# Padding the weight slots of a two-block layer: 64 bytes ahead, 192 behind

## What was changed

A pad of 16 float32 (64 bytes of each partition) is allocated ahead of the two weight slots, and one of 48 float32 (192 bytes) behind them. Nothing reads or writes the pads. All tiles of the large products then begin at 192 modulo 256 bytes.

```diff
         self.sb("right_tiles_at_64_bytes", [P, 8], side="right")
+        self.sb("left_weights_at_64_bytes", [P, 16])
         self.raw = self.sb("weights_raw", [P, 2, WK * P])
         self.parts = self.sb("weights_parts", [P, 2, 2, WK * P], F32R)
+        self.sb("left_tiles_at_256_bytes", [P, 48])
```

## The program it belongs to

```python
# first block
proj = h @ w_in                              # feeds four mixers (delta rule, two attentions, gated linear)
for i in range(4):
    gate = sigmoid(h @ w_gate[i] + b_gate[i])
    merged = merged + gate * (branches[i] @ w_branch_up[i])
x = x + rms_norm(merged @ w_out, norm_mix_post)
u = relu(rms_norm(x, norm_mlp_pre) @ w_mlp_in)
x = x + rms_norm((u * u) @ w_mlp_out, norm_mlp_post)
# second block
proj = h @ w_in_2                            # 11 slots of 512 channels: scan, convolutions, pooling
...
x = x + gate * (cat @ w_out_2)
return rms_norm(x, final_g)
```

## Baseline

| | |
|---|---|
| time, median of three runs | 2666.74 us (2665.34 to 2667.59) |
| the profiled execution's own time | 2665.41 us |
| its span in the trace | 2663.6 us, 34901 instructions |
| TensorE matmuls (PE) | 2583.7 us busy, 97% of the span, 14284 |
| TensorE weight loads (PEld) | 2048.4 us, 77%, overlapping the matmuls |
| VectorE (DVE) | 1642.5 us, 62% |
| ScalarE (ACT) | 1142.7 us, 43% |
| granted TensorE clock, mean | 0.994 of full speed |
| DMA | 289.77 MB moved, mean 109 GB/s |

### Profiler output for the unedited kernel

How to read it: one execution, slowest core, us unless ns; L and a number is a source line. 1 busy time by engine, 2 the same in 40 slices (tenths; PEclk the granted TensorE clock), 3 DMA queues, 4 the chain that set the end, 5 groups by cost and what they waited for, 6 DMA issues and landing times.

```text
span 2663.6 us, 34901 instructions
## 1 busy us (share of the span) xinstructions
PE 2583.7 (97%) x14284; PEld 2048.4 (77%) x14284; DVE 1642.5 (62%) x2140; ACT 1142.7 (43%) x1688; POOL 161.8 (6%) x290
## 2 busy tenths in 40 slices
PE   7999999999999999999999999999999999999999
PEld 6877777666877766778888888888876788888777
DVE  4365443534344355975987777765567899963854
ACT  5472222343433445543545465344578722233131
POOL 0112210000100000100112100000000000000000
PEclk9999999999999999999999999999999999999999
DMA  4423321110323211661344479763211111113251
GB/s 171 141 58 67 57 50 60 56 45 20 115 70 108 67 39 64 227 221 56 125 152 156 152 252 313 268 217 119 76 40 60 63 57 56 56 49 132 93 174 48
DMA packets 104591, 289.77 MB, mean 109 GB/s; under 512 B 11248, under 2 KB 16144, under 8 KB 104432
## 3 DMA queue, kind: packets, MB, share of 16 engines
q1 hardware_dynamic: 81136, 208.02, 23.2%
q0 software_dynamic: 23296, 79.51, 9.4%
HBM read 225.56 MB, written 61.93 MB: 108 GB/s over the span
## 4 chain that ended last, share of the span: by engine, by line
PE 42%; DVE 6%; ACT 2%; DMA 1%; issue 1%; DVEq 0%; SPq 0%; ACTq 0%
PE psum L319 17%; PE psum L3601 16%; PE psum L3897 3%; PE psum L5276 3%; PE psum L368 1%; DVE lru_convolved L4475 1%; DMA weights_raw_second<-in_w_mlp_back 1%; PE psum L384 0%; DVE pool_arena L5003 0%; PE psum L3955 0%; DMA weights_raw<-in_gain_rows 0%; DVE lru_gated_input L4486 0%; PE psum L4352 0%; DVE weights_parts L286 0%; PE psum L4558 0%
## 5 line engine op out<-in xcount | busy, mean ns | idle before, releaser
L319 PE MATMUL psum<-mixer_in,weights_parts 128*128 128x512 f32 x2016 | 469.6, 394 | 2.1 <-DVE weights_parts L286 2.1
L319 PEld LDWEIGHTS psum<-mixer_in,weights_parts 128*128 128x128 f32 x2016 | 378.2, 188 | 94.2 <-issue 9.7
L514 PE MATMUL psum<-hidden,weights_parts 128*128 128x512 f32 x1536 | 404.9, 410 | 9.5 <-ACT early_gate L537 8.6
L514 PEld LDWEIGHTS psum<-hidden,weights_parts 128*128 128x128 f32 x1536 | 283.5, 191 | 85.0 <-issue 19.2
L3601 PE MATMUL psum<-mixer_in,weights_parts 128*128 128x512 f32 x1104 | 255.5, 391 | 0.0
L286 DVE TENSOR_TENSOR weights_parts<-weights_raw,weights_parts 128x1024 fp32r<-128x1024 f32 (+2 forms) x110 | 107.4, 976 | 237.3 <-ACT weights_parts L268 237.2
L319 PE MATMUL psum<-hidden,weights_parts 128*128 128x512 f32 x1104 | 253.5, 391 | 0.0
L3601 PE MATMUL psum<-mlp_in,weights_parts 128*128 128x512 f32 x1080 | 250.9, 392 | 0.9 <-DVE weights_parts L3451 0.7
L319 PEld LDWEIGHTS psum<-hidden,weights_parts 128*128 128x128 f32 x1104 | 207.3, 188 | 45.5 <-issue 0.2
L3601 PEld LDWEIGHTS psum<-mixer_in,weights_parts 128*128 128x128 f32 x1104 | 207.3, 188 | 45.3
L3601 PEld LDWEIGHTS psum<-mlp_in,weights_parts 128*128 128x128 f32 x1080 | 202.5, 188 | 46.5 <-DVE weights_parts L3451 2.4
(11 more groups left out here) (572 smaller groups left out, 4049.4 us busy)
## 6 DMA issues: line engine op xcount, KB each, us to landing
weights_raw<-in_w_in SPq DMA_DIRECT2D x69, 512.0 KB, 3.6
hidden_sums_scratch<-y POOLq DMA_DIRECT2D x84, 256.0 KB, 2.8
weights_raw<-in_w_gate SPq DMA_DIRECT2D x32, 512.0 KB, 3.8
gate_scratch<-early_gate SPq DMA_DIRECT2D x64, 256.0 KB, 2.2
gate<-gate_scratch POOLq DMA_DIRECT2D x32, 512.0 KB, 4.5
weights_raw<-in_w_mlp_back SPq DMA_DIRECT2D x30, 512.0 KB, 5.5
weights_raw_second<-in_w_mlp_back SPq DMA_DIRECT2D x30, 512.0 KB, 5.1
mod_weights<-in_mod_w POOLq DMA_DIRECT2D x48, 256.0 KB, 4.2
```

Source lines behind the costliest of these rows:

```text
L319: mm = nc.tensor.matmul(c.psum[:, bank + h, 0:cols], c.parts[:, s, wp, at], moving(k, xp, h), start=(n < halves), stop=(n >= halves * (3 * ...
L514: mm = nc.tensor.matmul(c.psum[:, bank, :], c.parts[:, s, wp, at], self.hidden[:, k, xp, h * HALF:(h + 1) * HALF], start=(k == 0 and n == ...
```

## Timing with the edit

The kernel now needs 0.5% less time.

The kernel takes 2652.64 us (2652.16 to 2653.9) where the one before takes 2666.04 us over all its runs: a ratio of 0.995, with an interval of 0.994 to 0.996. It is faster by 13.4 us. The profiled execution took 2652.3 us, with a span of 2650.4 us.

What follows compares the result with a forecast made beforehand. TensorE, busy for 97% of the span, was taken as the bound; 0 from weight loads, 0 from splits and 0 to -1.4 us from moving weights turned 2666.7 into 2666 us, range 2660 to 2671 us.

Steps and rivals of the forecast that it cites:

- TensorE bounds the kernel where the change acts: Whole kernel: TensorE busy for 97% of the span, its matmuls unbroken where weight slots are used; no instruction, wait or transfer added.
- only the phase of the slots changes: Tile placement: pads sum to 256 bytes, so only weights_raw and weights_parts move, from 128 to 192 modulo 256.
- the trace before already shows both phases running at the same pace: Accesses to the two weight tiles: 128 and 192 run alike, giving 0 to -1.4 us in all.
- The duration of a weight load: Stationary operand: loads take 188 ns from weights_parts (128) and 188 ns from mixer_in (192), so 0 change.
- The pace of 229.3 ns: Hidden product, 1044 matmuls in 239.37 us: same pace claimed as 229.5 ns for 42 matmuls at L3897.
- The 5 ns between the medians 394 and 389: Moving operand, weights_parts against mlp_in: 5 ns on 288 matmuls, at most 1.4 us gained.
- The mirror image of the strongest rival: Large products: a collision of reads exists now and ends, giving 2629 us; faster by over 0.2% had chance 0.13.
- the rest of the sum is 0: Weight loads and VectorE splits: 0 change; subtractions take 689 ns from weights_raw (128), 688 ns from weights_raw_second (192).
- The rival itself: Some 7,500 large-product matmuls: equal phases collide, 5 ns each, adding 38 us, 2704 us; slower by over 0.2% had chance 0.08.

## Looking back

### Why the prediction was wrong

The prediction was no change, 2666 us, with a range of 2660 to 2671; the kernel took 2652.64 us. The main cause is that the change brings the moving and the stationary tile of each large product to the same start address modulo 256 bytes, and that a dense matmul then takes 226.9 ns and not 229.1.

**That TensorE bounds the kernel where the change acts, and that the pads add no instruction or wait: right.** Instruction counts are the same (34901, of them 14284 matmuls), and the change works inside stretches in which the matmuls follow one another without idle time.

**That only the phase of the slots changes, from 128 to 192, because the two pads add up to 256 bytes: right.** With the pads at 192 and 64 bytes or 128 and 128, which shift all that lies behind the weights in the same way, the kernel took 2688 and 2690 us, so the shift of the rest by 256 bytes brings nothing.

**That the trace before already shows both phases running at the same pace, so that weight loads, VectorE and moving tiles add up to 0 to -1.4 us: wrong, and this step failed.** The prediction asked at which place each tile lies, operand by operand, and compared weight loads (188 and 188 ns), VectorE reads (689 and 688 ns) and moving operands (394 and 389 ns) each by itself. The cause is a relation between two operands of one matmul: the pace depends on how far the starts of the moving and the stationary tile lie apart modulo 256 bytes. This is the main cause of the measured outcome, and it is shown: with the slots left at 128 and the tiles behind them moved to 128 as well, the products with hidden (one of those tiles) as moving operand went from 253.5 to 251.0 us while those with mixer_in, which lies on the right and was still at 192, stayed at 469.7 us (469.6 before); with the slots at 192 and the tiles behind them at 0 it was the other way round, 253.5 and 464.0 us. Only where both agree did a dense stream run at 226.9 ns a matmul.

Three of the prediction's readings hid it:

- The duration of a weight load does not show it. It was 188 ns before and after; the matmul stretches instead.
- The pace of 229.3 ns (the hidden product, slots at 128 stationary) and that of 229.5 ns (the row product, where the activations are stationary: mixer_in, at 192) were taken for the same pace at two phases, but they compared unlike things. The 42 matmuls of the row product, at 9.64 us, are a mixture: some 30 move mlp_in (192 on a stationary tile at 192) and 12 move the slots (128 on 192). The starts in the trace lie 227 ns apart (median) in the first kind and 233 in the second; the mixture comes out at 229.5 by chance. The same pieces take 9.54 us after.
- The 5 ns between the medians 394 and 389 was priced on the 288 matmuls that move the slots, 1.4 us, and these did lose 1.5 us. The row that answers for the others was in the trace and was not read: with the slots stationary the median was 392 ns, against 389 wherever both tiles were at 192. The groups that have a slot as an operand add up to 2019.8 us before and 2002.4 after, 17.4 us less; TensorE's busy time as a whole lost 16.5 us.

**The mirror image of the strongest rival, that the two reads collide now, at unequal places, and would stop doing so: its outcome is what happened,** at 2.2 ns a matmul and not the 5 ns of which the prediction made 2629 us. The rival itself, that equal places collide (2704 us), is the reverse of what the runs show.

**That the rest of the sum is 0: right for VectorE** (a subtraction takes 690 ns from either raw tile after, 689 and 688 before). Of the 16.5 us by which the matmuls shrank, 13.2 reached the span of the trace; idle time of TensorE took the other 3.3.

What stays open is how unequal places slow the stream. That the two reads get in each other's way when a weight load runs beside a matmul (in one dense stretch 196 us of loads lie within 237 us of unbroken matmuls) is only argued. When a third of the weights was put 128 bytes off, the long run of 1158 matmuls was as slow as with all of them off, 232.7 against 232.6 ns, so it isn't a fixed cost per displaced load.

### What to carry to other kernels

When a stream of matmuls of this kind (float32r, 128x128 by 128x512, each with its own weight load) has no gaps and still runs at several paces, sort its rows by the pair of tiles, not by one operand, and compare medians of the same shape: 389, 392 and 394 ns were three relations of two start addresses. Place stationary and moving tiles at the same offset modulo 256 bytes, and pad so that what lies behind keeps its offset: here the two pads brought 13.4 us together, but 5.6 us (the first) and 1.7 us (the second, whose interval reaches 0) alone. A mean over a piece of the chain is a pace only if the piece holds one kind of instruction.

### What the runs showed of the hardware

Pace of dense 128x128 by 128x512 matmuls in float32r, by the place of the moving and of the stationary tile modulo 256 bytes; the difference is moving less stationary, modulo 256; the run of 1158 matmuls in the chain of waits divided by its count, and the time of the kernel:

| moving | stationary | difference | 1158 matmuls | one | kernel |
|---|---|---|---|---|---|
| 192 | 192 | 0 | 262.80 us | 226.9 ns | 2652.6 us |
| 192 | 128 | 64 | 265.26 us | 229.1 ns | 2666.0 us |
| 192 | 64 | 128 | 269.30 us | 232.6 ns | 2688.0 us |
| 192 | 0 | 192 | 270.39 us | 233.5 ns | 2690.2 us |

Other places with the same difference behave alike: 128 on 128 has the median duration of 389 ns that 192 on 192 has, 0 on 192 (a difference of 64) the 392 ns of 192 on 128. The sign matters: 192 on 128 has a median of 392 ns, 128 on 192 one of 394. Only multiples of 64 bytes were tried. A multiple of 256 bytes more does not matter: mlp_in and mixer_in lie 341 times 256 bytes apart before the change and 340 times after, and their pair has a median of 389 ns both times, while 128 bytes off is slow.

These are the paces of long streams of one pair. After a change of pair a stream takes some matmuls to settle: with only the first pad, the slots at 192 on mixer_in at 192 follow mlp_in at 0 in the row product, twelve at a time, and have a median of 392 ns and not 389 although their places are equal; the first five of twelve start 231, 236, 228, 233 and 231 ns apart, the rest 226 to 227.

The Trainium skill's page "SBUF — State Buffer", section "Operand start alignment", says that an operand has only to start at a multiple of its element size, and that this is about what is legal, not about speed. All starts here keep that rule, and the pace still ranged from 226.9 to 233.5 ns. The Trainium skill's page "TensorE: Matmul & The Clock Gate", section "Back-to-back issue gap", gives N/2.4 + 2.5 ns as the gap of an isolated matmul at the full clock, about 216 ns for 512 columns, and about 131 ns for a stream of weight loads and matmuls of 512 columns. No stretch here reached either: the best was 226.9 ns at a granted clock of 1.00, and for this kernel the measurement decides.
